# Requests' delta step: q and k stationary in strips of 32 columns, the state moving

### What does this kernel compute?

```python
# one token: S is (Dk, Dv), a = exp(g)
# S_t = a_t S_{t-1} + beta_t k_t (v_t - a_t S_{t-1}^T k_t)^T,   o_t = S_t^T q_t
q = _l2n(q.reshape(B, T, DN_HEADS, DN_DK)) * (DN_DK ** -0.5)
k = _l2n(k.reshape(B, T, DN_HEADS, DN_DK))
...
o, s = _gated_delta(q, k, v, g, beta, s0.astype(jnp.float32))
o = o * lax.rsqrt(jnp.mean(o * o, axis=-1, keepdims=True) + EPS) * onorm_g * jax.nn.silu(zr)
```

### What does the change do?

The 64 pairs (q, k) become the stationary operand and the state moves. The pairs are grouped in four groups of 16 states. Each group writes its own 32 partitions of one PSUM tile, and the pair of state n of a group is loaded as 32 columns, of which two hold q and k and the others zero, so that the 16 products of a group accumulate to 32 rows: q and k of each state in its own two rows. The result, 128 rows of 128, is copied to SBUF by VectorE and turned once by TensorE to the layout of before. GpSimd writes the zeros at the start of the phase, and VectorE copies the pairs into their places. The 16 filling matmuls that stood behind the products are now eight ahead of the turn and eight behind it.

```diff
+    GROUPS, WIN = 4, 32
...
+        scratch = st["obT"][:].rearrange("p h t -> p (h t)")
+        qz = scratch[:, 0:GROUPS * WIN // 2 * (WIN + 2)].rearrange("p (j x) -> p j x", j=GROUPS)
+        qz_at = qz.rearrange("p j (l x) -> p j l x", x=WIN + 2)[:, :, :, 0:2]
+        prows = scratch[:, 5 * TP:5 * TP + P]
...
-        p2, p4 = pY[:, 0:P], pY[:, P:3 * P]
+        p2, p4, pR = pY[:, 0:P], pY[:, P:3 * P], pY[:, 3 * P:4 * P]
...
         def _(pe):
...
+            pe.wait_ge(placed, 1 + START)
             pe.wait_ge(step, 9 + START)
             pe.wait_ge(state_in, 16 * NB + START)
-            for r in range(NR):
-                last = pe.matmul(p3[:, r, :], S[:, r, :], qk[:, :, r], start=True, stop=True)
-            last.then_inc(mm, 1)
-            fill(per_tile // 3)
+            for n in range(WIN // 2):
+                for j in range(GROUPS):
+                    last = pe.matmul(pR[WIN * j:WIN * (j + 1), :], qz[:, j, WIN * n:WIN * (n + 1)], S[:, j * WIN // 2 + n, :],
+                                     start=(n == 0), stop=(n == WIN // 2 - 1))
+            last.then_inc(rows_done, 1)
+            fill(per_tile // 6)
+            pe.wait_ge(rows_kept, 1 + START)
+            pe.transpose(p3.rearrange("p r n -> p (r n)"), prows, consts[:, K_ID:K_ID + P]).then_inc(mm, 1)
+            fill(per_tile // 6)
...
         def _(v):
...
+            v.wait_ge(zeroed, 1 + START)
+            v.tensor_copy(qz_at, qk[:].rearrange("p n (j l) -> p j l n", j=GROUPS)).then_inc(placed, 1)
             v.wait_ge(mm, 3 + START)
...
+            v.wait_ge(rows_done, 1 + START)
+            v.tensor_copy(prows, pR).then_inc(rows_kept, 1)
             v.wait_ge(mm, 4 + START)
...
         @block.gpsimd
         def _(p):
 
+            p.memset(qz, 0.0).then_inc(zeroed, 1)
             p.wait_ge(step, 16 + START)
```

More of the change, by code:

```diff
@@ L2024, in request_delta @@
         high, low, done, kept = (ph.sem(n) for n in ("high", "low", "done", "kept"))
+        zeroed, placed, rows_done, rows_kept = (ph.sem(n) for n in ("zeroed", "placed", "rows_done", "rows_kept"))
         spilled = [ph.sem(f"spilled{j}") for j in range(2)]
```

### What does the profiler show before the change?

One profiled execution on the slowest core, in us unless ns is written; L12 is line 12 of the kernel. 1 busy time (PEld: TensorE's weight loads), 2 busy tenths in 40 slices (PEclk: granted clock), 3 DMA queues, 4 the chain that ended last, 5 costly groups with the idle time before them and its releaser, 6 DMA issues. The chain is left out here.

```text
span 1789.0 us, 28600 instructions
## 1 busy us (share of the span) xinstructions
PE 1642.5 (92%) x11737; PEld 1452.2 (81%) x11737; DVE 775.8 (43%) x1391; ACT 537.5 (30%) x914; POOL 190.9 (11%) x185
## 2 busy tenths in 40 slices
PE   3999999999999998969789899889997999999996
PEld 2599999999999988758664454459997999999995
DVE  1145545546546432343343334344445544444224
ACT  3243433333433422100023223333333322232222
POOL 0003123223223220210000000000002000000000
PEclk9899999999999997878779899999998999999997
DMA  5431230330331316169333343345222224332321
GB/s 180 138 95 56 64 107 24 95 97 28 101 95 31 115 45 171 53 179 290 102 93 105 116 131 122 123 156 195 84 82 61 81 76 123 95 94 67 98 66 48
DMA packets 233001, 182.57 MB, mean 102 GB/s; under 512 B 8726, under 2 KB 225295, under 8 KB 232681
## 3 DMA queue, kind: packets, MB, share of 16 engines
q1 hardware_dynamic: 211434, 166.02, 30.7%
q10 hardware_dynamic: 21440, 14.77, 2.7%
HBM read 166.31 MB, written 23.02 MB: 106 GB/s over the span
## 5 line engine op out<-in xcount | busy, mean ns | idle before, releaser
L744 PE MATMUL dn_pg<-proj_xh,dn_wh 128*128 128x260 f32 x960 | 200.7, 290 | 6.6 <-DVE dn_wl L1055 6.2
L744 PE MATMUL dn_pg<-proj_xh,dn_wl 128*128 128x260 f32 x960 | 199.3, 289 | 0.0
L744 PE MATMUL dn_pg<-proj_xl,dn_wh 128*128 128x260 f32 x960 | 198.2, 288 | 0.0
L2427 PE MATMUL ff_ps<-ff_xh,mixers_ff_wh 128*128 128x266 f32 x704 | 146.0, 289 | 12.1 <-DVE ff_xl L2565 7.6
L744 PEld LDWEIGHTS dn_pg<-proj_xh,dn_wh 128*128 128x128 f32 x960 | 148.3, 190 | 8.2 <-DVE dn_wl L1055 7.5
L744 PEld LDWEIGHTS dn_pg<-proj_xh,dn_wl 128*128 128x128 f32 x960 | 148.4, 190 | 0.0
L744 PEld LDWEIGHTS dn_pg<-proj_xl,dn_wh 128*128 128x128 f32 x960 | 148.4, 190 | 0.0
L2427 PE MATMUL ff_ps<-ff_xh,mixers_ff_wl 128*128 128x266 f32 x704 | 145.4, 288 | 0.0
L2427 PE MATMUL ff_ps<-ff_xl,mixers_ff_wh 128*128 128x266 f32 x704 | 145.0, 288 | 0.0
L2427 PEld LDWEIGHTS ff_ps<-ff_xh,mixers_ff_wh 128*128 128x128 f32 x704 | 111.5, 191 | 13.2 <-DVE ff_xl L2565 8.1
L2427 PEld LDWEIGHTS ff_ps<-ff_xh,mixers_ff_wl 128*128 128x128 f32 x704 | 111.4, 191 | 0.0
(11 more groups left out here) (500 smaller groups left out, 3278.1 us busy)
## 6 DMA issues: line engine op xcount, KB each, us to landing
all_ring<-in_w_gu SPq DMA_DIRECT2D x44, 512.0 KB, 5.2
all_ring<-in_w_in SPq DMA_DIRECT2D x32, 512.0 KB, 6.5
att_ada<-in_w_ada SPq DMA_DIRECT2D x16, 1024.0 KB, 5.3
dn_xs<-in_w_in SPq DMA_DIRECT2D x24, 512.0 KB, 3.8
ff_deep<-in_w_down SPq DMA_DIRECT2D x7, 1408.0 KB, 6.6
fr_ada<-in_w_ada SPq DMA_DIRECT2D x8, 1024.0 KB, 8.7
all_ring<-in_cache_sel_kv SPq DMA_DIRECT2D x64, 128.0 KB, 2.2
all_ring<-in_cache_win_kv SPq DMA_DIRECT2D x16, 512.0 KB, 6.3
```

The source lines that it names most:

```text
L744: last = pe.matmul(pg[:, j, c, 0:HALF], w[:, j, k, :], x[:, k, c * HALF:(c + 1) * HALF], start=(k == 0 and term == 0), stop=(k == KD - 1 a ...
L2427: last = pe.matmul(ps[:, bank(u), c, 0:HX], w[:, j, k, :], x[:, k, c * HX:(c + 1) * HX], start=(k == 0 and w is wh and x is xh), stop=(k = ...
```

### How long did it take before?

| | before |
|---|---|
| time, median of 3 runs | 1793.72 us (1791.76 to 1796.52) |
| span of the profiled execution | 1789.0 us |
| TensorE matmul, busy | 1642.5 us, 92% |
| TensorE weight load, busy | 1452.2 us, 81% |
| VectorE, busy | 775.8 us, 43% |
| ScalarE, busy | 537.5 us, 30% |
| GpSimd, busy | 190.9 us, 11% |
| the phase `rd`, from first to last instruction | 684.0 to 781.4 us of the span |

### What was expected?

The prediction took the kernel, and the changed stretch, to be bound by TensorE. It summed 1793.7 - 13.5 (products) - 1.0 (filling matmuls) + 0.6 (transpose and wait) to about 1780 us, and predicted 1780.5 us, range 1774 to 1789.

### What happened to the run time?

The kernel now needs 1.1% less time.

| | before | after |
|---|---|---|
| time, median | 1795.12 us of 4 runs (1791.76 to 1796.99) | 1773.63 us of 4 runs (1771.53 to 1779.13) |
| ratio of the times | | 0.9894, 95% interval 0.987 to 0.9919 |
| span of the profiled execution | 1789.0 us | 1777.3 us |
| TensorE matmul, busy | 1642.5 us | 1629.9 us |
| products of the state with q and k | 22.47 us | 3.63 us |

The kernel is faster by 1.1%, about 19 us if the ratio is applied to the median of before. The spans lie only 11.7 us apart, and they are no fair pair. The phase alone is the better measure: 784.39 - 684.00 = 100.39 us before and 768.20 - 686.11 = 82.09 us after, 18.3 us less.

A forecast was written before the change was run, and what follows sets the result against it.

The forecast's parts named there:

- What the products lose is lost to the end: Products of state with q and k: TensorE has no gap around them, so time saved shortens the kernel; stretch 22.6 us.
- The array overlaps neighbouring strips: Changed products: neighbours in different 32-column strips overlap, removing 13 to 14 us; chance 0.6; a serial run removes 6.5.
- The two passes of one product stay serial and the 64 products cost 9 us: Changed products, if strips overlap: only a product's two passes stay serial, about 0.14 us per product, 9 us in all.
- The long streams keep the clock up: Filling matmuls behind the products: 13 that took 2.6 us at half clock would take about 1.6, 1 us less.
- the turn and the wait: Added on TensorE: one transpose below 0.3 us and perhaps 0.3 us waiting for VectorE steps; 0.6 us in the sum.
- The filling matmuls' term: 13 filling matmuls behind the products: from 2.6 us at half clock to about 1.6, 1.0 us less in the sum.
- The memset and the placing copy cost nothing: GpSimd's memset and VectorE's placing copy run under the first filling tiles and cost nothing.
- The way to the other side: Changed products: strips serial and clock not held, 128 passes take about 31 us, 8 more; kernel 1802 us; slower 0.05.

### Why was the prediction right, and where a step missed?

**What decided the time.** The 64 products of the states with q and k (each is two matmul instructions in float32, called passes here) stood on TensorE without a gap before or behind them, and the change cut their stretch from 22.47 us to 3.63 us. Two causes make this up. With the changed kernel's products issued strip by strip, so that neighbouring passes no longer go to different strips of 32 columns, the stretch took 12.86 us at a granted clock of 1.00 and the kernel 1785.23 us against 1792.48; with two strips alternating it took 6.72 us and the kernel 1778.47; with four, 3.63 us and 1773.36. So 9.2 us of the stretch come from four strips streaming at once, and 9.6 us from the exchange of roles with the clock that it keeps. The greater part of those 9.6 us is the clock, by an estimate from the trace of before: its first 46 passes started within 5.0 us at a granted clock of 1.00, 0.11 us apiece, which makes 14 us for 128, where 22.5 were taken because the clock fell to 0.50 after about 5 us of the stretch. At full clock the exchange itself gives almost nothing, since a pass of one strip starts 0.109 us behind the last; the remaining 1 us or so arises mainly where one strip gives way to the next and passes come closer. What the exchange gives is a stream that keeps the clock and fits into a strip.

**"What the products lose is lost to the end"**: right. The phase became 18.2 to 18.3 us shorter in two profiles of the changed kernel, and the medians lie 19 to 21 us apart.

**"The array overlaps neighbouring strips"**, held with a chance of 0.6: right. The Trainium skill, TensorEngine Tiling (Array Packing), section Theoretical Speedup, states up to four times for a dimension of at most 32. By that rule, the trace nearly agrees: 12.86 / 3.63 = 3.5.

**"The two passes of one product stay serial and the 64 products cost 9 us"**: this term was mis-sized. They cost 3.63 us. That the two passes of a product stay serial was right: passes of one strip start 0.109 us apart. The prediction then charged 0.14 us for each product, one behind another; in fact four strips were at work at once, each on a product of its own, and the price of a pass fell to 0.028 us, about a quarter of the 0.100 us that it costs on average strip by strip. A pass alone had been put at 0.125 us from the nearest matmuls with 256 columns, and this too was a quarter too high. This one term is 5.4 us of the difference between the forecast of 1780.5 us and the measured 1773.6 us. (The sum as written gives 1779.8 us; no term stands for the other 0.7.)

**"The long streams keep the clock up"**: right in the stretch and behind it. The granted clock was 1.00 through the products in all three orders of strips (one, two or four at work side by side). The 7.79 us between the products and the first outer product became 6.82. The forecast was 1.0 us less for the filling matmuls and 0.6 us more for the turn and the wait added behind it, 0.4 net, and 0.97 were measured. The filling matmuls' term was too small: it counted 2.6 us of half clock, and the kernel before had 3.12 us of it, which full clock shortens by 1.56 us (the row of before from the last product on; the granted clock is the third number from the end):

```profile
728.38:731.50 3.12, 3.12 (x15) 3.12 (x16) 1.35 (x6) 0.00 (x0) 0.00 (x0) 0.50 0.00 0
```

The difference of 1.56 and 0.97 is the 0.6 us put down for the turn and the wait.

**"The memset and the placing copy cost nothing"**: right in effect, less safely than it was said. The memset took 1.92 us but started only 8.4 us into the phase, and VectorE, which waited 4.9 us for it, ended its next two copies 11 us into the phase, as before. The products come another 11 us later.

**What the prediction had not seen**: 1.6 us were given back 8 us into the outer products, where the clock stood at half for 3.4 us in both profiles of the changed kernel. The kernel before, and the variants with one or two strips at a time, went through the same place at full clock with the same wait of 1.2 us ahead of it. What decides between them was not tested and stays open. That this loss offset part of the mis-sized terms was luck: without it the time would have been further under the forecast. As it is, the median of 1773.6 us lies at the lower end of the range of 1774 to 1789 us, 0.4 us under it; the ratio of 0.9894, applied to the 1793.7 us that the forecast started from, gives 1774.7.

**The way to the other side** was that the strips run serially and the clock falls, at 1802 us. Neither came. For the old form the fall of the clock could not be averted by mixing: with its products spread in groups of 16 passes between filling matmuls, the clock still fell, stayed at 0.50 for 27 us, and the kernel took 1799.73 us against 1792.48.

### What carries over to other kernels?

When many matmuls load a large matrix to move two columns past it, look at the granted clock of that stretch before anything else: here it was 0.50 for most of it, and mixing in other matmuls only slowed those too. Where it is as low, make the small operand stationary, put neighbours into different strips of the array, and keep the strip index innermost in the loop: the same 128 instructions took 12.86 us in one order and 3.63 in the other. In such streams, price by the spacing of the starts; a matmul's median duration was 272 to 273 ns in every order.

### What did the runs show of the hardware?

- The strips scaled almost evenly: 0.100 us a pass with one strip at work, 0.0525 with two, 0.028 with four, all with 32 stationary and 128 moving columns in full float32. Passes in different strips started 6 to 7 ns apart, passes in one strip 0.109 us. The Trainium skill, TensorE: Matmul & The Clock Gate, section Measured speedup vs the span model, has 2.38 times for three column strips with 512 moving columns; the runs here have none with three, but two and four gave 1.91 and 3.54 times.
- The same work varied by 7 us between two executions of one kernel: 1009.1 and 1002.3 us for 6173 matmuls. The granted clock goes with it: from 100 to 200 us behind the phase, first in the first profile of the changed kernel, then in the second:

```profile
868.20:968.20 100.00, 91.81 (x441) 59.51 (x441) 36.66 (x81) 25.24 (x64) 2.96 (x2) 0.85 0.29 90
```

```profile
868.37:968.37 100.00, 91.83 (x460) 59.39 (x458) 38.47 (x85) 27.86 (x69) 2.96 (x2) 0.90 0.32 100
```

- GpSimd's first instruction of the phase started 8.4 us after the phase's first DMA, in both profiles of the changed kernel, though the profile shows nothing that it waited for. The kernel's own code has a candidate that no run tested: at the end of every phase GpSimd clears and resets each semaphore of that phase, two instructions apiece which do not count as busy, and the memset stands behind these in its list. Its line (count and duration, first and last start, idle time ahead):

```profile
L2216 POOL MEMSET all_obT<- x1: 1915/1915/1915, 694.5 to 694.5; 128x2176 f32 x1
  issue: 11.3, 1
  DVE all_obT L2174: 4.9, 1
```
